# Scratch laid out in long runs, y normalised a chunk later, and the last block's y tiles taken singly

**Profiler page.** The page is one execution under the profiler, slowest core; times in us unless marked ns, Lnnn a source line. Parts: engine busy times, 40 slices in busy tenths (PEclk is TensorE's granted clock), DMA queues, the critical chain, the costliest instruction groups (busy, mean ns, idle before and its releaser), DMA issues. The chain is left out here.

```text
span 2088.2 us, 29248 instructions; the slowest of 8 cores (2038.4 to 2088.2 us)
## 1 busy us (share of the span) xinstructions
PE 1701.6 (81%) x9695; PEld 881.9 (42%) x9695; DVE 1268.9 (61%) x3098; ACT 1016.2 (49%) x2152; POOL 950.0 (45%) x991
## 2 busy tenths in 40 slices
PE   5598599897899999999999746867676768676885
PEld 2243264343455555555555423433343434343432
DVE  2575567674465766766656636564656656565754
ACT  1132123214577877877777644453434444444531
POOL 1365356684111211223313166554656575747544
PEclk9899789899999999999999767988898989898997
DMA  9866541768854565464545443737292938373643
GB/s 242 185 230 204 151 148 52 165 177 174 183 149 129 154 176 151 158 165 137 154 123 160 161 123 96 257 100 234 81 302 82 282 102 274 111 258 126 206 162 126
DMA packets 262310, 347.26 MB, mean 166 GB/s; under 512 B 71568, under 2 KB 225296, under 8 KB 250896
## 3 DMA queue, kind: packets, MB, share of 16 engines
q1 hardware_dynamic: 161888, 244.91, 36.5%
q10 hardware_dynamic: 79984, 80.05, 12.5%
q0 software_dynamic: 20288, 20.45, 6.9%
HBM read 258.43 MB, written 108.40 MB: 176 GB/s over the span
## 5 line engine op out<-in xcount | busy, mean ns | idle before, releaser
L65 PE MATMUL ps<-hB,W 128*128 128x512 bf16 x1536 | 369.0, 384 | 0.0
L83 POOL TENSOR_TENSOR qr<-rt,rt 128x512 bf16<-128x512 f32 x128 | 241.8, 1921 | 176.2 <-DVE rt L83 164.3
L65 PE MATMUL ps<-hT,WA 128*128 128x512 bf16 x1024 | 242.2, 393 | 50.3 <-DVE rt L83 35.8
L71 ACT ACTIVATE Pb<-sm,orow 128x256 bf16<-128x256 f32 (+1 forms) x384 | 182.1, 475 | 97.4 <-DVE orow L92 97.1
L65 PEld LDWEIGHTS ps<-hB,W 128*128 128x128 bf16 x1536 | 144.4, 99 | 146.7 <-issue 11.4
L86 POOL TENSOR_SCALAR ob<-tnh 128x512 bf16<-128x512 f32 x128 | 100.5, 785 | 226.8 <-ACT tnh L71 211.3
L65 PE MATMUL ps<-W,hB 128*128 128x512 bf16 x768 | 183.5, 382 | 5.2 <-DVE rt L83 5.2
L65 PEld LDWEIGHTS ps<-hT,WA 128*128 128x128 bf16 x1024 | 101.3, 101 | 180.9 <-DVE rt L83 42.6
L89 DVE SCALAR_TENSOR_TENSOR cacc<-xm,convw,cacc 128x512 f32<-128x512 bf16 x192 | 159.7, 832 | 6.8
L71 ACT ACTIVATE tnh<-ps 128x512 f32<-128x512 f32 x224 | 131.5, 587 | 54.9 <-PE ps L65 47.8
L92 DVE CUSTOM_DVE_ANT_0 sm<-ps,masks 128x256 f32<-128x256 f32 (+1 forms) x384 | 128.3, 390 | 47.6 <-DMA o_d<-orow 32.6
(11 more groups left out here) (176 smaller groups left out, 3483.4 us busy)
## 6 DMA issues: line engine op xcount, KB each, us to landing
wr<-wbf_d SPq DMA_DIRECT2D x56, 1024.0 KB, 7.7
xt<-x SPq DMA_DIRECT2D x32, 512.0 KB, 10.1
xr<-x ACTq DMA_DIRECT2D x32, 512.0 KB, 9.2
y<-xr SPq DMA_DIRECT2D x32, 512.0 KB, 8.3
o_d<-orow SPq DMA_DIRECT2D x96, 132.0 KB, 3.3
q_d<-qr SPq DMA_DIRECT2D x96, 128.0 KB, 1.9
orr<-o_d ACTq DMA_DIRECT2D x21, 528.0 KB, 10.1
W<-w_in POOLq DMA_DIRECT2D x9, 1024.0 KB, 25.6
```

Of the source, the lines that this page charges most:

```text
L65: return self.real.matmul(*a, **k) if self.real is not None else Nothing()
L71: return self.real.activation(*a, **k) if self.real is not None else Nothing()
L83: return self.real.tensor_tensor(*a) if self.real is not None else Nothing()
```

**Old kernel.**

- median of 3 runs: 2099.98 us
- profiled execution: own time / span: 2090.01 us / 2088.2 us
- busy PE, DVE, ACT, POOL: 81%, 61%, 49%, 45% of the span
- DMA packets in all / under 2 KB: 262310 / 225296
- DMA packets, last 898 us / under 2 KB: 91584 / 71689
- packets of queue q10 (ScalarE's loads), last 898 us: 79289, 79.87 MB
- issue to landing of gac, zmc, orr loads (median): 12.6, 14.3, 10.1 us
- waits 1250 to 2030 us, PE (transposes) for DVE `e`: 103.6 us in 24 waits
- the same, PE for the DMA of `wr`: 19.8 us in 7 waits
- last `out` products (start 2051.14 us) to the end of the span: 37.1 us
- stage boundary: ACT idle up to 1227.91 us, at the loads of `orr` and `zac` of block 1: 20.44 us

**Computes.**

```python
# x (8, 4096, 1024) f32, D = 1024, one layer
ada = silu(c) @ w_ada + b_ada;  shift, scale, gate = split(ada, 3)
h = layer_norm(x) * (1 + scale) + shift
q_a, k_a, v_a, z_a, x_m, z_m, o_m, g_a, g_m = split(h @ w_in)      # 8192 columns
# branch A: three dilated windows (128,1) (512,4) (2048,16), rotary q and k, merged by log-sum-exp
o_att = sum_g softmax_g(lse_g) * attention_g(q_g, k, v)
y_att = (o_att * silu(z_a)) @ w_pa
# branch B: mLSTM in chunks of 128, 4 heads of 256
xc = silu(causal_conv(x_m))
log_i, log_f = gates(xc, x_m);  hm = mlstm_chunkwise(q(xc), k(xc), v(x_m), log_i, log_f)
hm = layer_norm_per_head(sigmoid(o_m) * hm) * mh_norm_w + skip_m * xc
y_m = (hm * silu(z_m)) @ w_pm
merged = sigmoid(g_a) * y_att + sigmoid(g_m) * y_m
res = 2**0.25 * x + gate * (merged @ w_out)
y = layer_norm(res) * ln_g + ln_b
```

**Patch.** Five things. (1) The scratch tensors of x_m, conv output, both gates' inputs and attention outputs get layouts in which one load of the third stage reads one long run per partition (2 or 8 KB in place of 8 runs of 256 B or 1 KB; 3168 B in place of three runs of 1056 B, in one DMA in place of three). The store of `xm` is cut into 256 B runs instead of 1 KB. (2) Output rows of block it-2: `y` 0, 1 move from the start of chunk 1 to its end, `yg` 0, 1 and `y` 2, 3 into chunk 2; the loads of x go behind `pm2` of chunk 2 and `pm5`, `pm6` of chunk 3; the fourth merge of attention goes to the end of chunk 0. (3) The last block's `out` tiles are taken row tile by row tile, each with its own factors, scale and addition (the addition on DVE). (4) The gates' sums begin in the last step of stage two. (5) In iteration 0 a chunk's `in` comes ahead of the former chunk's `num`.

```diff
-    xm_d = scratch("xm_d", [8, P, S_LEN])
-    xc_d = scratch("xc_d", [8, P, S_LEN])
+    xm_d = scratch("xm_d", [NBLK * 4, P, D])
+    xc_d = scratch("xc_d", [NBLK, P, 8 * BLK])
...
-    ga_d = scratch("ga_d", [8, P, S_LEN])
-    zm_d = scratch("zm_d", [8, P, S_LEN])
-    o_d = scratch("o_d", [3, S_LEN, 264], F32)
+    ga_d = scratch("ga_d", [NBLK, P, 8 * BLK])
+    zm_d = scratch("zm_d", [NBLK, P, 8 * BLK])
+    o_d = scratch("o_d", [S_LEN, 3, 264], F32)
...
+            if it == NBLK + 1:
+                dense = [pl_ for k in range(4) for pl_ in (("out", it - 2, k), ("out", it - 2, 4 + k), ("y", it - 2, k), ("yg", it - 2, k))]
...
-            chunk = [("in", a, t)] if t or it else []
+            chunk = [("in", a, t)] if it else []
...
-                      ("cb", a, t, 3), ("st", a, t, 2), ("st", a, t, 3), ("num", a, t, 0), ("num", a, t, 1)]
+                      ("cb", a, t, 3), ("st", a, t, 2), ("st", a, t, 3)] + ([("in", a, t + 1)] if it == 0 and t < 3 else [])
+            chunk += [("num", a, t, 0), ("num", a, t, 1)]
...
-        if it >= 2 and 1 <= t < 3:
-            for k in (2 * t - 2, 2 * t - 1):
-                behind("num1" if it < NBLK else "none", ("yg", it - 2, k))
-            behind("in" if it < NBLK else ("hnt0" if t == 1 else "pa4"), ("y", it - 2, 2 * t - 2), ("y", it - 2, 2 * t - 1))
+        if 2 <= it <= NBLK:
+            if t == 1:
+                behind("num1" if it < NBLK else "hnt7", ("y", it - 2, 0), ("y", it - 2, 1))
+            elif t == 2:
+                behind("S" if it < NBLK else "pa5", ("yg", it - 2, 0), ("yg", it - 2, 1))
+                behind("st2" if it < NBLK else "pm0", ("y", it - 2, 2), ("y", it - 2, 3))
+                behind("num1" if it < NBLK else "none", ("yg", it - 2, 2), ("yg", it - 2, 3))
...
-            behind("num1", ("merge", a, 3))
+            places.append(("merge", a, 3))
...
-            begin += {..., 2: [("num0", ("ld", "x", b, 0)), ("num1", ("ld", "x", b, 1))], 3: [("num0", ("ld", "x", b, 2)), ("num1", ("ld", "x", b, 3))]}[t]
+            begin += {..., 2: [("pm2", ("ld", "x", b, 0)), ("pm2", ("ld", "x", b, 1))], 3: [("pm5", ("ld", "x", b, 2)), ("pm6", ("ld", "x", b, 3))]}[t]
...
-                sp.dma_start(out=xm_d[n][:, cols_], in_=xm[jj % 3][:, 3:515])
+                sp.dma_start(out=xm_d[4 * b:4 * b + 4, :, n * P:(n + 1) * P].rearrange("c p n -> p c n"), in_=xm[jj % 3][:, 3:515].rearrange("p (c n) -> p c n", c=4))
...
-                    for name in ((("pa", "gm0", "pm0") if b else ()), ("gm1",), ("pm1", "out0"), ("out1",))[t]:
+                    for name in ((("pa", "gm0", "pm0") if b else ()), ("gm1",), ("pm1",), ("out0", "out1"))[t]:
                         load_w(b, name)
-                if it >= 2 and 1 <= t < 3:
-                    store_y(it - 2, 2 * t - 2)
-                    store_y(it - 2, 2 * t - 1)
+                if it >= 2 and t == 2:
+                    for k in range(4):
+                        store_y(it - 2, k)
...
+            elif kind == "out" and place[1] == NBLK - 1 and place[2] >= 4:      # POOL: factors of one row tile
+                rstd(mv3[:, k, 1:2], mv3[:, k, 0:1], rs3[:, k:k + 1], nm3[:, k:k + 1], g_ry, b, k)
...
-            ac.dma_start(out=xmc[c % 2][:], in_=xm_d[:, :, c * P:(c + 1) * P].rearrange("j p n -> p j n"))
+            ac.dma_start(out=xmc[c % 2][:].rearrange("p j n -> p (j n)"), in_=xm_d[c])
...
-            for g in range(3):
-                ac.dma_start(out=orr[:, :, g, :], in_=o_d[g][a * BLK:(a + 1) * BLK, :].rearrange("(t p) c -> p t c", p=P))
+            ac.dma_start(out=orr[:].rearrange("p t g c -> p t (g c)"), in_=o_d[a * BLK:(a + 1) * BLK].rearrange("(t p) g c -> p t (g c)", p=P))
...
                 ve.tensor_tensor(xr[k][:], xr[k][:], lng_bc[:], ALU.mult).then_inc(*v_g.inc(b, k))
+                if b == NBLK - 1:
+                    ve.wait_ge(*v_g.of(b, k))
+                    ve.tensor_tensor(xr[k][:], xr[k][:], lnb_bc[:], ALU.add).then_inc(*v_g.inc(b, k, "last"))
```

More of the change, by code:

```diff
@@ L454, in o_rows @@
         if g == 0:
-            return o_d[0][p0 * BLK + m * P:p0 * BLK + (m + 1) * P, :]
+            return o_d[p0 * BLK + m * P:p0 * BLK + (m + 1) * P, 0, :]
         if g == 1:
-            return o_d[1][p0 * BLK:(p0 + 1) * BLK, :].rearrange("(i r) c -> r i c", r=4)[m]
-        return o_d[2][p1 * 2048:(p1 + 1) * 2048, :].rearrange("(i r) c -> r i c", r=16)[4 * p0 + m]
+            return o_d[p0 * BLK:(p0 + 1) * BLK, 1, :].rearrange("(i r) c -> r i c", r=4)[m]
+        return o_d[p1 * 2048:(p1 + 1) * 2048, 2, :].rearrange("(i r) c -> r i c", r=16)[4 * p0 + m]
     def GM_PM(b):
@@ L485, in c_places @@
             chunk += [("cb", a, t, 0), ("S", a, t), ("cb", a, t, 1), ("st", a, t, 0), ("cb", a, t, 2), ("st", a, t, 1),
-                      ("cb", a, t, 3), ("st", a, t, 2), ("st", a, t, 3), ("num", a, t, 0), ("num", a, t, 1)]
+                      ("cb", a, t, 3), ("st", a, t, 2), ("st", a, t, 3)] + ([("in", a, t + 1)] if it == 0 and t < 3 else [])
+            chunk += [("num", a, t, 0), ("num", a, t, 1)]
         places = [("ogt", b, k) for k in range(4)] if t == 0 and 1 <= it <= NBLK else []
         share = [SHARE.get(c_[0] + str(c_[-1]), SHARE.get(c_[0], 0)) for c_ in chunk]
-        total = sum(COST[d_[0]] for d_ in dense)
+        total = sum(COST.get(d_[0], 0) for d_ in dense)
         taken = 0
@@ L532, in c_places @@
         if 1 <= it <= NBLK:
-            begin += {0: [("cb3", ("ld", "hT", b, 0))], 1: [], 2: [("num0", ("ld", "x", b, 0)), ("num1", ("ld", "x", b, 1))], 3: [("num0", ("ld", "x", b, 2)), ("num1", ("ld", "x", b, 3))]}[t]
+            begin += {0: [("cb3", ("ld", "hT", b, 0))], 1: [], 2: [("pm2", ("ld", "x", b, 0)), ("pm2", ("ld", "x", b, 1))], 3: [("pm5", ("ld", "x", b, 2)), ("pm6", ("ld", "x", b, 3))]}[t]
         for behind, load in begin:
@@ L707, in store_tile @@
             kind, n = STEPS[s][i]
-            cols_ = slice(b * BLK, (b + 1) * BLK)
             if kind == "xm":
@@ L711, in store_tile @@
                 sp.wait_ge(*a_ev.of(b, s, i))
-                sp.dma_start(out=xm_d[n][:, cols_], in_=xm[jj % 3][:, 3:515]).then_inc(*d_xm[jj % 3].inc(b, n))
+                sp.dma_start(out=xm_d[4 * b:4 * b + 4, :, n * P:(n + 1) * P].rearrange("c p n -> p c n"), in_=xm[jj % 3][:, 3:515].rearrange("p (c n) -> p c n", c=4)).then_inc(*d_xm[jj % 3].inc(b, n))
                 return
@@ L722, in store_tile @@
             else:
-                dst = (ga_d if kind == "ga" else zm_d)[n][:, cols_]
+                dst = (ga_d if kind == "ga" else zm_d)[b][:, n * BLK:(n + 1) * BLK]
             at = obn(b, kind, n)
@@ L734, in store_step @@
                 sp.wait_ge(*v_xc.of(jj))
-                sp.dma_start(out=xc_d[s - 1][:, b * BLK:(b + 1) * BLK], in_=xc[jj % 3][:]).then_inc(*d_xc[jj % 3].inc(jj))
+                sp.dma_start(out=xc_d[b][:, (s - 1) * BLK:s * BLK], in_=xc[jj % 3][:]).then_inc(*d_xc[jj % 3].inc(jj))
             sp.wait_ge(*a_o.of(u))
@@ L751, in sync_prog @@
                     sp.wait_ge(*d_ob[at % 4].of(at))
-                sp.dma_start(out=xcc[0][:], in_=xc_d[:, :, 0:BLK].rearrange("j p n -> p j n")).then_inc(*d_cxc[0].inc(0))
+                sp.dma_start(out=xcc[0][:].rearrange("p j n -> p (j n)"), in_=xc_d[0]).then_inc(*d_cxc[0].inc(0))
                 for c in range(2):
-                    sp.dma_start(out=xmc[c][:], in_=xm_d[:, :, c * P:(c + 1) * P].rearrange("j p n -> p j n")).then_inc(*d_cxm[c].inc(c))
+                    sp.dma_start(out=xmc[c][:].rearrange("p j n -> p (j n)"), in_=xm_d[c]).then_inc(*d_cxm[c].inc(c))
                     sp.dma_start(out=omc[c][:], in_=om_d[c * P:(c + 1) * P, :]).then_inc(*d_com[c].inc(c))
@@ L761, in sync_prog @@
         phase2_done(sp)
-        for g in range(3):
-            sp.dma_start(out=orr[:, :, g, :], in_=o_d[g][0:BLK, :].rearrange("(t p) c -> p t c", p=P)).then_inc(*d_cor.inc(0))
+        sp.dma_start(out=orr[:].rearrange("p t g c -> p t (g c)"), in_=o_d[0:BLK].rearrange("(t p) g c -> p t (g c)", p=P)).then_inc(*d_cor.inc(0))
         sp.dma_start(out=zac[:], in_=za_d[0:BLK, :].rearrange("(t p) c -> p t c", p=P)).then_inc(*d_cza.inc(0))
@@ L780, in store_y @@
         def store_y(b, k):
-            sp.wait_ge(*g_y.of(b, k))
+            sp.wait_ge(*(v_g.of(b, k, "last") if b == NBLK - 1 else g_y.of(b, k)))
             sp.dma_start(out=y_d[b * BLK + k * P:b * BLK + (k + 1) * P, :], in_=xr[k][:]).then_inc(*d_y[k].inc(b))
@@ L910, in rstd @@
         def rstd(var, mean, out, nmo, s, *key):
-            pl.tensor_tensor(out, var, eps4, ALU.add).then_inc(*s.inc(*key, "e"))
+            n = out.shape[1]
+            pl.tensor_tensor(out, var, eps4[:, 0:n], ALU.add).then_inc(*s.inc(*key, "e"))
             pl.wait_ge(*s.of(*key, "e"))
-            pl.tensor_tensor(out, out, mhalf4, ALU.pow).then_inc(*s.inc(*key, "rs"))
-            pl.tensor_tensor(nmo, mean, neg4, ALU.mult).then_inc(*s.inc(*key, "neg"))
```

(51 more changed lines are left out.)

**Predicted.** In the third stage no engine is full: a block takes 109 us, PE works 79.8, about 29 are waits. 49 + 6 - 5 = 50 us gained gives 2050 us, range 2010 to 2085 us.

**Outcome.** Run time went down by 1.2%.

The changed kernel takes 2080.86 us (median of 20 runs), the kernel before 2102.88 us; the ratio is 0.9883, with a 95% interval of 0.9858 to 0.9907. That is a gain of 1.2%, or 24.6 us (the medians themselves are 22.0 us apart), about half of what was forecast. The profiled execution took 2091.03 us, above its kernel's median, so its span says little beside that of before; its stretches do.

What follows compares the result with a forecast made beforehand.

Steps and rivals of the forecast that it cites:

- 49 from the third stage: Third stage: both waits touched by the change together give 7 us for each of 7 blocks, 49 us.
- Step one: Third stage, start of chunk 1: y out of the way, factors ahead of the merge; 3 to 4 us per block.
- Step two: Third stage, ScalarE's loads: one `orr` DMA, longer packets, later x cut 10.69 us to about 4; gain 5 to 6.
- The slower side's story in the forecast: Stage two: 256 B `xm` stores delay `o_d` stores, 0.3 us in each of 96 steps; 2125 us; slower 0.05.
- The boundary, 6 us: Boundary before the third stage: early sums and early `in` may give 6 us; GpSimd's merges stay.
- The end, 5 us lost: First `out` product to the end: DVE runs serially per tile, 42 us instead of 37, 5 us lost.
- The term of 42 us: First `out` product to the end: 8.7 us per tile on DVE times 4, plus start and store.

**Why the prediction was right in its direction and wrong in its size.**

The forecast was 2050 us, a gain of 50 us: 49 from the third stage, 6 from the boundary before it, 5 lost at the end. Measured were 24.6 us (2102.88 to 2080.86 us, ratio 0.9883 with 0.9858 to 0.9907). The third stage is measured here by its seven block periods, from the start of GpSimd's first `yminT` product to the start of its last, as the median of the eight cores. The main cause of the outcome: the long runs of the new scratch layouts take 25 us off these periods (723 to 698 us with the layouts alone), and cost some 10 us in the second stage. The new order of y adds nothing to it (699 us with both), because a new stall takes the place of the one that the layouts remove: ScalarE waits for y's store to land before it reloads x.

- **Step one: y's scaling moved out of the way and its factors computed ahead of the merge were to give 3 to 4 us per block. Right as a wait, worth nothing as time in this change.** PE's waits for the tile `e` of DVE, at its transposes, fell from 103 to 77 us over seven periods, 3.7 us each. But with the order alone the seven periods took 725.0 us instead of 723.4. The gain shows only when the stall of step two is gone as well: the periods then take 676.0 us, 22 us under the layouts alone. The order also has a cost that was not in the sum: PE's waits for DVE's `mT` rose from 4.5 to 15.1 us (median of the cores).
- **Step two: "one `orr` DMA, fewer and longer packets ahead of it and x loaded later should leave about 4 us". This is the step that failed.** ScalarE's stall at its loads was to fall from 10.7 to about 4 us; it was 8.5 us in the block read after. The issue of `orr` and `zac` did shrink, from 8.9 to 1.0 us. What stands in its place is the landing of y. Before the change ScalarE hardly waited for it (1.3 us in the block read, 0.2 us in the median over eight cores and five blocks each); after it the wait is 6.5 us. The stores of y 0 and 1 had been moved later as well, to chunk 2, so ScalarE came to the reload only 4.8 us after the first store's issue, instead of 7.0, and the second store took 11.2 us to land instead of 7.1. The forecast had moved the reload and forgotten that its condition had moved with it. Why the landing takes longer was not isolated. With the layouts alone PE's waits for ScalarE's `e` fell from 17.6 to 0.5 us over the seven periods (median of the cores): ScalarE still waited 2.1 us for the landing, but its next input came later than that. With both parts they were 25.9 us. With the reloads put one chunk later and nothing else changed, they were 1.2 us, though the stores took 11.9 us to land; the seven periods took 676.0 us instead of 699.2, and the kernel 2057.48 us, ratio 0.9812 (0.9748 to 0.9876). So of the 49 us that were forecast for the third stage 47 are there when this wait is taken away.
- **The second stage was not in the sum, and this is the other thing that failed.** It took 682.2 us before and 692.6 us after. The slower side's story in the forecast, stores of x_m in 256 B runs that hold up the `o_d` stores behind them, named it, but at 0.3 us for each of 96 steps (the measured 10 us are 0.1 us for each) and with a small chance. With the old layouts and the new order it was 681.5 us, so the layouts cause it. All waits of engines for stores in that stage came to 85 us before and with the order alone, to 100 to 106 us in the four kernels with all the new layouts, and to 91.5 us with x_m's layout alone put back, where the stage took 686.7 us. That points to x_m's stores for part of it; but the four kernels themselves lie between 688.3 and 694.0 us, so how large a part stays open. With the attention outputs' layout alone put back the stage took 707.6 us, five cores 707 to 712 and three 686 to 690, which neither convicts nor clears their rows. The Trainium skill, DMA: Bandwidth & Descriptors, section Specifications, says that transfers under 512 B fall short of line rate because they are read, modified and written. The landing of x_m's stores does not show it here: from issue to landing they took 4.5 us both before, in 1 KB runs, and after, in 256 B runs (median of the cores).
- **The boundary, 6 us: 3.8 us.** From the second stage's last product to the exponentials of the gates it took 12.2 us before and 8.4 us after. Taking a chunk's `in` ahead of the former chunk's `num` in iteration 0 gave nothing: from there to the first `yminT` it is 101 us in both.
- **The end, 5 us lost: about 1 us.** The term of 42 us from the first `out` product to the end was too long: it took 37.6 us. One row tile took 8.0 us on DVE, not 8.7, and the start and the last store 5.6 us instead of 7. From the last `yminT` product to the end it was 73.5 us in the changed kernel and 72.6 us with the old end and all else changed.

By medians of the cores the parts sum to 24 + 4 - 10 - 1.5 = 16 us without the first stage. The slowest core gains more, since before the change half of the cores took 731 to 741 us for the seven periods and none of the changed kernel's took over 720. The first stage, whose code is the same, took 473 us in the one trace of before and 479 to 488 us in seven others, the changed kernel and the one with the order alone among them; why was not found, and single spans were therefore not used for sizes.

**What to carry to other kernels.**

When a load is moved later to keep clear of a store, look up where that store now stands: what counts is the distance between the two, and an engine that both computes and issues loads stands still for what is left of the store's landing time. Two changes that each shorten a wait on the same chain must be tried apart, since here one part took back what the other had given, and a third edit of one line was worth about as much as the layouts. Longer runs paid here because an engine that also computes issues the loads, and the bill for them came where the data is stored.

**What the runs showed of the hardware.**

- The time to issue a DMA differed with what had been issued ahead of it. `omc` (256 KB) took 0.44 us to issue in most places of the changed kernel and 11.12 us behind `xr`, `orr`, `zac` and an `xmc` of 1024 runs of 256 B; `orr` took 5.52 us for three and 0.45 us for one. ScalarE's arithmetic stood still meanwhile (9.80 us in the first case).
- With the long runs and the late reloads the cores came out alike: seven periods of 707 to 741 us before, 675 to 680 us then. The longer four cores before the change (731 to 741 us) went with more waiting of PE for the weights' DMA, 15.7 to 19.3 us against 2.4 to 6.5 us on the other four; with the late reloads it was 0.4 to 3.3 us on all eight. Which of the two is the cause was not tested.
- At the end, DVE's pass of 128x1024 f32 with two SBUF inputs took 1.22 to 1.23 us with GpSimd idle, and up to 3.37 us (four in 8.92 us) while GpSimd added on tiles of the same size. The Trainium skill, SBUF — State Buffer, section SBUF: two separate sides, says that DVE with two SBUF inputs and a GpSimd operation that reads SBUF hold their shared ports exclusively for a whole instruction; these durations agree with that. It fits with it that the serial chain, 2.45 us for both passes of a tile, cost about 1 us against the overlapped one.
